# A tenth home for the expert weights, a new order of the expert pair, and tables loaded by hand

### Which function is being tuned?

```python
def moe(h, w_router, b_router, w_gate_up, b_gate_up, w_down, b_down):
    logits = xt @ w_router + b_router
    top_v, top_i = lax.top_k(logits, TOP_K)
    gate = jax.nn.softmax(top_v, axis=-1)
    ...
    gu = xb @ w_gate_up[e] + b_gate_up[e]          # 1024 x 2048 per expert
    gt = jnp.minimum(gu[..., :D_EXPERT], 7.0)
    up = jnp.clip(gu[..., D_EXPERT:], -7.0, 7.0)
    act = (up + 1) * (gt * jax.nn.sigmoid(gt * 1.702))
    return act @ w_down[e] + b_down[e]             # 1024 x 1024 per expert
...
x = x + moe(rmsnorm(x, ln2), ...)
y = rmsnorm(x, ln_f)
```

### Which lines change?

- A tenth home. The constants and the arrays of the expert part are laid out anew, and home 3 is now `WORK` 520 to 4616, where constants of the first part lie. The homes' order changes, and the counter is raised at other places ahead of the loop. The load of unit 3 (and so of all behind it) also waits for the residual's input, the second norm's weights and the router's.
- The residual's input `x_prompt` is loaded by GpSimd into `h2` later than before; `ln_f` is loaded near the end of the weight stream; the gate/up biases are held as four rows blocks, once for the first expert and once for the rest.
- One `XG` in place of two. The gather of half 1 runs inside the first expert's gate/up matmuls of the pair itself, that of half 0 inside the second expert's; ahead of the loop only half 0 is gathered. The loop over pairs is unrolled fully on TensorE.
- ScalarE loads the table of Sigmoid and that of Sqrt in every pair by a one-element activation each.
- The final sum's four banks are signalled one by one; before, two by two.
- In the attention, the scaling of the probabilities by 1/sum goes from VectorE to ScalarE.

```diff
-        UNIT = [view(RING, 4096 * 5, 4096), view(RING, 4096 * 2, 4096), view(RING, 4096 * 3, 4096), view(RING, 4096 * 4, 4096),
-                view(WORK, 13256, 4096), view(WORK, 24504, 4096), view(RING, 0, 4096), view(RING, 4096, 4096),
-                view(WORK, 2792, 4096)]
+        UNIT = [view(RING, 4096 * 5, 4096), view(RING, 4096 * 2, 4096), view(RING, 4096 * 3, 4096), view(WORK, KEPT, 4096),
+                view(WORK, 13256, 4096), view(RING, 4096 * 4, 4096), view(WORK, 24504, 4096), view(RING, 0, 4096),
+                view(RING, 4096, 4096), view(WORK, 4616, 4096)]
...
                     for x in range(12):
                         n = 12 * i + x
+                        if n == 3:
+                            sp.wait_ge(S_("ld_acc"), 48)
+                            sp.wait_ge(S_("ld_ln2"), 16)
+                            sp.wait_ge(S_("ld_router"), 48)
                         sp.wait_ge(S_("unit_used"), used + max(n + 1, least))
...
+            def scaled(h):
+                act.wait_ge(S_("rinv"), h + 1)
+                for t, (c0, c1) in enumerate(((0, 128), (128, 384))):
+                    v = ssb[:, h % 2, c0:c1]
+                    A_.ready(nc.scalar.activation(v, v, ACT.Copy, scale=rinv[:, h, t:t + 1]), "pn", 2 * h + t + 1)
...
             with act.Fori(0, passes) as p:
+                with act.Fori(0, NE // 2) as pair:
+                    pr = act.snap(p * (NE // 2) + pair)
+                    gathered(1, pr * 2 + 2, BY)
+                    table(ACT.Sigmoid, pr * 2 + 1)
+                    sigmoid(pr * 2)
...
+                    act_transposed(pr * 2)
+                    gathered(0, pr * 2 + 3, BX)
+                    sigmoid(pr * 2 + 1)
+                    expert_rows(pr * 2, pr * 12 + 20)
+                    act_transposed(pr * 2 + 1)
+                    table(ACT.Sqrt, pr * 2 + 2)
+                    expert_rows(pr * 2 + 1, pr * 12 + 22)
-            A_(nc.scalar.activation(lss[:1], eps[:1], ACT.Sqrt))
             for m in range(2):
-                act.wait_ge(S_("cmb_full"), m + 1)
                 for g in range(2):
+                    act.wait_ge(S_("cmb_full"), 2 * m + g + 1)
...
                 if c == 2:
                     after(pe, "ma7")
                     pe.sem_inc(S_("unit_used"), 1)
+                if c == 3:
+                    pe.sem_inc(S_("unit_used"), 2)
...
             out_projection(0, 0)
+            after(pe, "mb7")
+            pe.sem_inc(S_("unit_used"), 2)
...
-            after(pe, "ma7", "mb7")
-            pe.sem_inc(S_("unit_used"), 3)
...
             def gate_up(i, e_, pr, landed):
                 for k in range(KD):
+                    if e_ and k == 2:
+                        act_T(pr * 2 + 1)
                     if e_ and k == 4:
                         pe.wait_ge(S_("actT_out"), pr * 2 + 2)
-                        gather(1)
+                        pe.wait_ge(S_("sel_next"), pr * 4 + 4)
+                        gather(0, BX)
+                    if e_ == 0 and k == 2:
+                        pe.wait_ge(S_("y_out"), pr * 2 + 1)
+                        pe.wait_ge(S_("samp_out"), pr * 2 + 1)
+                        gather(1, BY)
...
                 gate_up(i, 0, pr, landed)
                 combine(pr + 1, pr * 2 + 1, selgT_e[1])
-                pe.wait_ge(S_("sel_next"), pr * 4 + 4)
-                pe.wait_ge(S_("actT_out"), pr * 2 + 1)
-                gather(0)
-                pe.wait_ge(S_("up"), pr * 2 + 1)
-                bias(pr * 2 + 2, pick_e[1])
-                pe.wait_ge(S_("xgT_out"), pr * 2 + 3)
-                act_T(pr * 2 + 1)
                 pe.wait_ge(S_("selg"), pr * 4 + 4)
                 for n in range(4):
                     last = nc.tensor.transpose(PS[BY][:, n * 128:(n + 1) * 128], selg_e[n // 2][:, n % 2, :], C["ident"])
                 last.then_inc(S_("selgT_full"), 1)
+                pe.wait_ge(S_("up"), pr * 2 + 1)
+                pe.wait_ge(S_("ld_ebias"), 64)
+                bias(pr * 2 + 2, pick_e[1], ebias)
                 gate_up(i, 1, pr, landed)
```

More of the change, by code:

```diff
@@ L49 @@
 P_LN1, P_MU, P_W0, P_A0, P_KK, P_KA, P_RK, P_GW, P_GB, P_N = 0, 8, 22, 26, 30, 34, 38, 42, 46, 50
-CONST_NAMES = ["ident", "ones", "head_sum", "head_mean", "lo8", "up8", "up16", "up32", "strict", "incl",
-               "neg_incl", "before", "slots", "idstack", "quad"]
+CONSTS = (("ident", 128), ("ones", 128), ("slots", 128), ("idstack", 64), ("quad", 72), ("head_sum", 128), ("head_mean", 128),
+          ("lo8", 128), ("up8", 128), ("up16", 128), ("up32", 128), ("strict", 128), ("incl", 128), ("neg_incl", 128), ("before", 128))
+KEPT = 520
+EARLY = 1672
+HOMES = 10
 def shape_constants():
@@ L68, in shape_constants @@
         m[n] = np.take_along_axis(np.ones((128, 128)) * m[n], 64 * (p // 64) + c % 64, axis=1)
-    mats = np.concatenate([(np.ones((128, 128)) * m[n]).astype(np.float32) for n in CONST_NAMES], axis=1)
+    mats = np.concatenate([(np.ones((128, 128)) * m[n]).astype(np.float32)[:, :w] for n, w in CONSTS], axis=1)
     def bucket(d):
@@ L164, in bc @@
             return ap.broadcast_to(shape)
-        mats = view(WORK, 0, len(CONST_NAMES), 128)
-        C = {n: mats[:, i, :] for i, n in enumerate(CONST_NAMES)}
-        sm = [128 * len(CONST_NAMES)]
+        starts = [sum(w for _, w in CONSTS[:i]) for i in range(len(CONSTS))]
+        C = {n: view(WORK, at, w) for (n, w), at in zip(CONSTS, starts)}
+        C["before"] = view(WORK, 24320, 128)
+        assert starts[5] == KEPT and starts[-1] == EARLY
+        sm = [EARLY]
         def small(*dims):
@@ L270, in build, with kept @@
         dtmp = view(WORK, 20744 + 1024, NCH, 4, 64)
-        UNIT = [view(RING, 4096 * 5, 4096), view(RING, 4096 * 2, 4096), view(RING, 4096 * 3, 4096), view(RING, 4096 * 4, 4096),
-                view(WORK, 13256, 4096), view(WORK, 24504, 4096), view(RING, 0, 4096), view(RING, 4096, 4096),
-                view(WORK, 2792, 4096)]
[L276 to L282, removed]
+        UNIT = [view(RING, 4096 * 5, 4096), view(RING, 4096 * 2, 4096), view(RING, 4096 * 3, 4096), view(WORK, KEPT, 4096),
+                view(WORK, 13256, 4096), view(RING, 4096 * 4, 4096), view(WORK, 24504, 4096), view(RING, 0, 4096),
+                view(RING, 4096, 4096), view(WORK, 4616, 4096)]
+        acc = view(WORK, 4616, NM, D)
+        gsamp = view(WORK, 8712, PASSES * NE)
+        accs = view(WORK, 8872, 512)
+        late = [17352]
+        def kept(n):
+            v = view(WORK, late[0], n)
+            late[0] += n
+            assert late[0] <= 17576
+            return v
+        eps2, sq2, rs2, lss2, most, thr, marks = [kept(n) for n in (1, 3, 3, 1, 1, PASSES, PASSES)]
+        lnfb = view(RING, 12288, D)
+        wr = view(WORK, 24032, KD, NE)
+        brow_r = view(WORK, 24288, NE)
         h2 = view(WORK, 10184, NM, D)
@@ L319, in build @@
         sg = place(512)
-        XG = [place(2, 4, 2, SLOT), view(WORK, 17576, 2, 4, 2, SLOT)]
+        XG = place(2, 4, 2, SLOT)
         actT = place(4, 128)
@@ L327, in build @@
         selg_e = [selg, place(2, 128)]
-        pick_e = [pick, place(SLOT)]
+        ebias = place(512)
+        pick_e = [pick, view(WORK, 9384, SLOT)]
+        ebias0 = actT.rearrange("p c s -> p (c s)")
         npass = sb("npass", 1, I32)
@@ L402, in _ @@
             load_win(0, "b")
-            load(WORK[:, 128:128 * len(CONST_NAMES)], A["c_mats"][:, 128:], "ld_mats")
+            load(WORK[:, 128:EARLY], A["c_mats"][:, 128:EARLY], "ld_mats")
             load_win(1)
@@ L509, in load_pairs @@
                             src = wdn[bass.ds(first + j, 1), u * 512:(u + 1) * 512, :].rearrange("a (p j) n -> p (a j n)", j=4)
-                        sp.dma_start(UNIT[n % 9], src).then_inc(S_(f"ld_u{n % 9}"), 16)
-            with sp.Fori(0, 5) as t:
-                load_pairs(3, sp.snap(t * 6), sp.snap(t * 36))
+                        sp.dma_start(UNIT[n % HOMES], src).then_inc(S_(f"ld_u{n % HOMES}"), 16)
+            with sp.Fori(0, 3) as t:
+                load_pairs(5, sp.snap(t * 10), sp.snap(t * 60))
             load_pairs(1, 30, 180)
@@ L518, in _ @@
                 with sp.Fori(1, passes) as p:
-                    with sp.Fori(0, 5) as t:
-                        load_pairs(3, sp.snap(t * 6), sp.snap(p * (6 * NE) + t * 36), 9)
+                    with sp.Fori(0, 3) as t:
+                        load_pairs(5, sp.snap(t * 10), sp.snap(p * (6 * NE) + t * 60), HOMES)
                     load_pairs(1, 30, sp.snap(p * (6 * NE) + 180))
+            sp.wait_ge(S_("unit_used"), sp.snap(passes * (6 * NE) + (HOMES + 183 - 6 * NE)))
+            load(lnfb, A["ln_f"].unsqueeze(0).broadcast_to([128, D]), "ld_lnf")
             for m in range(2):
@@ L595, in _ @@
             exponents(1)
+            scaled(0)
+            scaled(1)
             project(14, 16)
@@ L601, in _ @@
                 exponents(h + 3)
+                scaled(h + 2)
+                scaled(h + 3)
                 project(17 + h, 18 + h)
```

(81 more changed lines are left out.)

128 lines of the change are left out of this document (61 added, 67 removed).

### Where does the old version spend its time?

One profiled execution on the slowest core, in us unless ns is written; L12 is line 12 of the kernel. 1 busy time (PEld: TensorE's weight loads), 2 busy tenths in 40 slices (PEclk: granted clock), 3 DMA queues, 4 the chain that ended last, 5 costly groups with the idle time before them and its releaser, 6 DMA issues.

```text
span 1276.9 us, 18583 instructions
## 1 busy us (share of the span) xinstructions
PE 1204.8 (94%) x7592; PEld 590.1 (46%) x7592; DVE 339.3 (27%) x655; ACT 208.3 (16%) x421; POOL 87.0 (7%) x64
## 2 busy tenths in 40 slices
PE   6999999999999999999998989999898989898997
PEld 5877789875543433434333333324242433333332
DVE  1068497566411111111111111011111111111102
ACT  3133253320310110111011001000110101010002
POOL 0161003711000000000000000000000000000001
PEclk9999999999999999999999999999999999999999
DMA  9879450158699999999999999999999999999994
GB/s 318 196 249 300 141 210 12 37 191 339 272 379 428 428 427 429 428 426 428 428 429 425 429 428 427 427 428 429 427 428 428 428 428 428 427 428 427 428 427 185
DMA packets 52656, 458.76 MB, mean 359 GB/s; under 512 B 7092, under 2 KB 10844, under 8 KB 28004
## 3 DMA queue, kind: packets, MB, share of 16 engines
q1 hardware_dynamic: 49972, 452.22, 86.2%
q0 software_dynamic: 1824, 5.12, 1.7%
q10 hardware_dynamic: 784, 0.28, 0.1%
HBM read 453.74 MB, written 3.82 MB: 358 GB/s over the span
## 4 chain that ended last, share of the span: by engine, by line
PE 60%; DMA 29%; DVE 6%; ACT 2%; POOL 1%; issue 1%; SPq 0%; DVEq 0%; ACTq 0%; POOLq 0%
DMA ring<-in_w_gate_up 29%; PE ps L1902 24%; PE ps L1409 8%; PE ps L1923 7%; PE ps L1835 6%; PE ps L1882 3%; PE ps L1740 2%; PE ps L1844 2%; DVE work L904 2%; PE ps L1911 1%; DVE ring L904 1%; PE ps L1385 1%; PE ps L1727 1%; DVE ring L949 1%; PE ps L1657 1%
## 5 line engine op out<-in xcount | busy, mean ns | idle before, releaser
L1902 PE MATMUL ps<-ring,work 128*64 128x512 f32 x1456 | 326.5, 596 | 32.8 <-DMA ring<-in_w_gate_up 30.8
L1902 PEld LDWEIGHTS ps<-ring,work 128*64 128x64 f32 x1456 | 100.9, 137 | 236.9 <-issue 190.7
L1299 DVE TENSOR_SCALAR work<-ps 128x512 f32<-128x512 f32 x32 | 22.1, 692 | 529.0 <-PE ps L1902 529.0
L1409 PE MATMUL ps<-work,ring 128*128 128x264 f32 x672 | 156.4, 392 | 2.3 <-ACT work L552 2.2
L1902 PE MATMUL ps<-work 128*64 128x512 f32 x592 | 132.7, 594 | 11.6 <-DMA work<-in_w_gate_up 11.6
L1409 PEld LDWEIGHTS ps<-work,ring 128*128 128x128 f32 x672 | 127.5, 192 | 28.1 <-issue 6.2
L1923 PE MATMUL ps<-ring,work 128*64 128x512 f32 x608 | 137.3, 597 | 0.0
L1923 PE MATMUL ps<-work 128*64 128x512 f32 x416 | 93.3, 593 | 0.6 <-DMA work<-in_w_down 0.6
L1317 DVE SCALAR_TENSOR_TENSOR work<-work 128x512 f32<-128x512 f32 x32 | 24.0, 752 | 240.9 <-ACT work L775 240.9
L1902 PEld LDWEIGHTS ps<-work 128*64 128x64 f32 x592 | 42.4, 137 | 95.2 <-issue 88.9
L1923 PEld LDWEIGHTS ps<-ring,work 128*64 128x64 f32 x608 | 41.2, 137 | 92.7 <-issue 90.5
(11 more groups left out here) (276 smaller groups left out, 889.8 us busy)
## 6 DMA issues: line engine op xcount, KB each, us to landing
ring<-in_w_gate_up SPq DMA_DIRECT2D x91, 2048.0 KB, 36.3
ring<-in_w_down SPq DMA_DIRECT2D x38, 2048.0 KB, 40.1
work<-in_w_gate_up SPq DMA_DIRECT2D x37, 2048.0 KB, 36.8
work<-in_w_down SPq DMA_DIRECT2D x26, 2048.0 KB, 39.2
ring<-in_w_in SPq DMA_DIRECT2D x5, 3072.0 KB, 16.4
ring<-in_w_out SPq DMA_DIRECT2D x1, 4096.0 KB, 14.1
ring<-in_w_in SPq DMA_DIRECT2D x2, 1536.0 KB, 9.0
ring<-in_cache_k SPq DMA_DIRECT2D x16, 192.0 KB, 7.5
```

Of the source, the lines that this page charges most:

```text
L1299: v.tensor_scalar(gt, PS[BG][:, :], LIMIT, None, ALU.min).then_inc(S_("gt"), 1)
L1409: last_ = mm(psum(job, T), w, hT[:, k, :], start=k == 0, stop=k == KD - 1)
L1902: last = mm(PS[bnk][g * 64:g * 64 + 64, :], lhs, UNIT[n % 9][:, w0 + base + g * 512:w0 + base + (g + 1) * 512], start=False, stop=k == KD - 1)
```

### How long did it take before?

| | before |
|---|---|
| time, median of 3 runs | 1281.88 us (1279.92 to 1286.2) |
| the profiled execution | 1278.74 us |
| its span | 1276.9 us |
| TensorE busy (matmul) | 1204.8 us, 94% |
| VectorE busy | 339.3 us, 27% |
| ScalarE busy | 208.3 us, 16% |
| HBM read | 453.74 MB |
| TensorE waiting for gate/up weights | 30.8 + 11.6 us |

### What happened to the run time?

The kernel now needs 1.1% less time.

| | before | after |
|---|---|---|
| time, median | 1281.88 us (3 runs, 1279.92 to 1286.2) | 1268.72 us (4 runs, 1268.58 to 1270.01) |
| the profiled execution | 1278.74 us | 1268.58 us |
| its span | 1276.9 us | 1266.8 us |
| ScalarE busy | 208.3 us | 272.6 us |
| VectorE busy | 339.3 us | 327.3 us |

A fourth timed run of the kernel before took 2027.95 us and is left out of its median. The ratio of after to before is 0.9893, with a 95% interval of 0.9871 to 0.9915. The kernel became 13.2 us faster by the medians; the two profiled executions differ by 10.1 us.

The account below looks back on a forecast made before the run. The prediction took the stream of expert weights as the bound from about 360 us; 4.9 + 2 + 2 + 1.2 gave some 10 us, of which 9 were kept, so 1273 us, range 1266 to 1279.

Parts of the forecast that it names:

- the kernel is bound by the stream from about 360 us on: From about 360 us to the end: expert weights stream at 427 to 429 GB/s while TensorE keeps some idle time.
- a tenth home puts one unit, 4.9 us, into time in which the queue was empty: Stretch up to 335.7 us, some 11 us of it empty: a fourth 2 MB unit loads there, 4.9 us gained.
- the first unit is used about 2 us earlier: Way into the loop: one of two gathers ahead moves into it, bringing the rest of the stream forward, 2 us.
- Moving the scaling of the attention's probabilities to ScalarE may cost a little in the first stage: Attention, first stage: a possible small cost, for which 9 us was kept of some 10 us.
- the gather behind the last unit that TensorE waits for goes from there, 2 us: End of the loop: the second gather, 2.15 us, runs earlier in the pair, covered by the weights' wait; 2 us less.
- the table load in advance and the single signals bring 1.2 us: Behind the last expert: 1.23 us table load done in advance, four sums release squares one by one; about 1.2 us less.
- The danger that I named: In every pair: TensorE waits 5 us more, over 1 us beyond slack, sixteen times; about 1292 us; chance of slower 0.05.

### Why the prediction came out right in its total and wrong in three of its terms

The main cause of the 13.2 us is that the stream of expert weights, which sets the end, got ahead: one more 2 MB unit was loaded while the queue had been empty (the DMA engines were busy 0% of the time from 330 to 335 us before, and 66% after), and the first load into a used home was issued at 350.7 instead of 355.0 us. From about 360 us the stream runs at 428 GB/s almost to the end. So what starts it earlier arrives at the end in full, and more or less work of TensorE or ScalarE in the loop changes little. Three things put it ahead:

- The tenth home, 4.9 us. With nine homes in an otherwise changed kernel the time was 1273.65 instead of 1268.72 us.
- The scaling of the attention's probabilities on ScalarE, 2 to 5 us. Made alone in the kernel before, it took the median from 1283.74 to 1278.63 us; undone alone in the changed kernel, it cost 7.8 us in the median of five runs (two of them only 2.2 and 3.6), and why it cost more there is open.
- A shorter way from the routing into the loop, 2.8 us in the traces: one gather of 2 us less, and the bias matmuls in one step of 1.09 us instead of two of 1.07. Putting a gather back there made the kernel 2.5 us slower.

With two terms from medians and two from traces they add up to 4.9 + 5.1 + 2.8 + 0.35 for the tail, 13.2 us, as much as was measured; but the scaling's term is loose, with an interval of 1.7 to 5.9 us, so the exact agreement is partly luck. The two traces alone, 10.1 us apart, have 1.5 us in the first part, 2.8 on the way into the loop and 6.05 in the loop.

Point by point:

- That the kernel is bound by the stream from about 360 us on: right. Some 30 us of additional gathers, spread over all pairs, made the loop only 2.7 us longer (912.31 us instead of 909.60), and a loop that began 6.1 us later, with a second gather ahead of it, ended 6.2 us later and so passed its late start on one for one.
- That a tenth home puts one unit, 4.9 us, into time in which the queue was empty: right in kind and size by the medians (4.9 us); the traces show 5.7 us between the loop with nine homes and with ten. Where the 0.8 us on top comes from is open.
- That the first unit is used about 2 us earlier: too small. The first issue that a used home allows went from 355.0 to 350.7 us, 4.3 us. The stretch into the loop gave 2.8 us, since a step of bias matmuls had gone beside the gather, and the first part gave 1.5 us in these two traces.
- "Moving the scaling of the attention's probabilities to ScalarE may cost a little in the first stage": wrong in sign. This step failed most. I had asked only whether ScalarE has time for it, and not what VectorE does meanwhile: a scaling that takes 0.29 to 0.35 us alone took 2.6 to 3.6 us when a product of GpSimd ran beside it, and ended within 0.2 us of that product's end. TensorE, waiting for it, then lost more by its clock. The cue was in the trace of before: three of VectorE's scalings there take 3.54, 2.63 and 2.67 us, while equal ones take 0.29 to 0.35.
- That the gather behind the last unit that TensorE waits for goes from there, 2 us: it brought nothing. From the last pair's fourth unit to the final sum it was 44.43 us before and 44.33 after. I had taken TensorE's work behind that unit as the end's bound and had not asked when the down weights come: with the gather gone TensorE reaches them early and waits 1.18 us. Six units of the stream lie between this unit and the second one of down weights, 29.4 us at 4.9 us each, and the distance was 30.28 us before and 30.18 after. So by this estimate the stream bound this stretch as well, and less than 1 us of the 2 could be had.
- That the table load in advance and the single signals bring 1.2 us: 0.35 us. With both undone in the changed kernel the stretch from the final sum to the last norm is 7.30 instead of 6.95 us. I had counted the load's whole length, but most of it ran beside the matmuls of the sum that the squares need in any case. Of this nothing is seen in the span, because the last stores took 0.59 us longer to land.
- The danger that I named, that one home for the gathered tokens and two table loads in every pair would hold TensorE up by 5 us per pair, did not come. ScalarE is busy 64 us longer and TensorE's waits for gate/up weights fell from 42 to 26 us; none of TensorE's listed waits in the loop is for a gathered token. The trace even has three table loads in each pair: besides the two put in by hand, the pair's first copy brings one. The Trainium skill (ScalarE: Activation LUTs, What ACT_TABLE_LOAD costs) gives about 1283 ns for a load; the trace agrees, with 1283 ns in the mean of the 32 put in by hand.

So the total came out right by errors that cancel: 2.9 us of the sum, the gather and most of the tail, weren't there, and the scaling in the first part and the bias step on the way into the loop brought what I had not counted. The forecast of 1273 us was 4.3 us above the measured 1268.7, within the range of 1266 to 1279.

The 10.1 us between the two profiled executions and the 13.2 us between the medians differ because the kernel before varies from run to run, and its profiled execution (1278.7 us) was faster than any of its timed ones. Two such variations were traced, 1.7 us in the kernel before and 4.4 us in the changed kernel with nine homes, both in the first part, ahead of the loop. That the kernel before's runs above 1283 us are of the same kind is inferred from the run with the scaling moved, where they became rarer; none of them was traced. The kernel after was timed four times only, within 1.4 us, while each of the variants near it (nine homes, a second gather ahead of the loop or in each pair, the old tail) spread over 4.2 to 6.0 us; that it never has such slower runs itself is not shown.

### What carries over to other kernels?

In a kernel that ends in a long stream at full bandwidth, look for the moment from which the queue no longer runs dry. A buffer more is worth one transfer there if the queue is empty ahead of it, and each microsecond by which the first buffer is given back counts in full. What relieves the computing engines inside the stream should be counted as zero until it is clear what they would wait for next. And where VectorE and GpSimd both work on SBUF, compare the durations of equal VectorE instructions: an outlier that ends with a GpSimd instruction is a wait that no table of waits lists.

### What did the runs show of the hardware?

- **VectorE standing still for GpSimd.** A float32 scaling of 128x128 from SBUF to SBUF took 0.29 us, and 2.63, 2.67, 3.42 us beside a GpSimd product of 3.44 us, which it never outlasted by more than 0.2 us. The product kept its 3.4 us, and a reduction of 128x1536 on VectorE kept its 1.75 us beside one. The Trainium skill (SBUF — State Buffer, Who interferes with whom) says that VectorE in a 2-port mode and GpSimd share a pair of ports under an exclusive lock, so that the one that comes second stands still for the whole of the other's instruction, and names `tensor_scalar` among the operations concerned; the trace agrees. The same section of the Trainium skill gives ScalarE ports of its own, and in the kernel after its four scalings took 1.92 us (from 90.91 us) inside two GpSimd products (86.76 to 93.74 us).
- **A wait costs more than its length.** In the changed kernel with nine homes, after TensorE had stood still for 4.35 us, its granted clock was 1.00 up to 235 us, 0.50 from 235.5 to 238.5 us, the lower of its levels (1.2 GHz), and 1.00 again from 239 us; the two groups of 64 matmuls took 3.05 and 2.66 us instead of 2.08 and 2.03. After a wait of 1.56 us at the same place, in the kernel after, the clock stayed at 1.00. After a wait of 3.60 us in the attention, with the scaling back on VectorE, it was again at 0.50, from 100 to 102 us.
- **A small difference in issuing grows.** SyncE took 5.5 us for 16 small loads in five of the nine traces and 6.45 to 6.71 us in the other four, with the same instructions. Those four, all with the scaling on ScalarE, have a first part 3.3 to 4.8 us longer than the kernel after. In the one followed step by step (nine homes, 4.4 us) the way goes over GpSimd, a reduction on VectorE, the masks queued behind it, and TensorE's clock.
